# One row fetch per expert pass in a hybrid decoder layer: residual, normed row, gate row and routing weights side by side

**Profile.** One profiled execution on the slowest core, in us unless ns is written; L12 is line 12 of the kernel. 1 busy time (PEld: TensorE's weight loads), 2 busy tenths in 40 slices (PEclk: granted clock), 3 DMA queues, 4 the chain that ended last, 5 costly groups with the idle time before them and its releaser, 6 DMA issues.

```text
span 5477.5 us, 78236 instructions; the slowest of 8 cores (5354.3 to 5477.5 us)
## 1 busy us (share of the span) xinstructions
PE 3220.2 (59%) x23017; PEld 1711.3 (31%) x23017; DVE 2032.3 (37%) x4983; ACT 1652.3 (30%) x2633; POOL 1624.5 (30%) x1376
## 2 busy tenths in 40 slices
PE   3668557775457773667754716455555445555555
PEld 0234334443334442344432402222222222222222
DVE  0236453554434543445544332222223222222323
ACT  0235544443534442444433401111111111111111
POOL 1213141222222221412211223343433333334343
PEclk7889788997778986789975958777777777777777
DMA  9434535434334445321112532342232344323210
GB/s 156 151 61 68 95 104 111 89 88 64 88 107 90 92 86 75 104 77 63 53 34 89 157 92 92 96 151 96 75 119 85 110 141 145 100 87 101 70 34 12
DMA packets 269006, 508.07 MB, mean 93 GB/s; under 512 B 136139, under 2 KB 153291, under 8 KB 251712
## 3 DMA queue, kind: packets, MB, share of 16 engines
q0 software_dynamic: 138240, 266.82, 20.5%
q1 hardware_dynamic: 130368, 236.23, 15.1%
HBM read 933.48 MB, written 168.76 MB: 201 GB/s over the span
## 4 chain that ended last, share of the span: by engine, by line
PE 29%; issue 16%; DVE 15%; another core or an unknown queue 14%; DMA 13%; ACT 6%; POOL 5%; DVEq 1%; SPq 1%; ACTq 0%; POOLq 0%
PE ps L682 6%; PE ps L757 4%; DMA B_wg<-wsc_g,B_widx 4%; PE ps L1380 3%; PE ps L714 2%; ACT A_pT L848 2%; PE ps L1350 2%; POOL A_h2f L1182 2%; DMA A_ot<-od 2%; PE ps L773 2%; PE ps L698 2%; PE ps L673 2%; PE ps L1357 2%; DVE B_tb L1531 1%
## 5 line engine op out<-in xcount | busy, mean ns | idle before, releaser
L1350 PE MATMUL ps<-B_wg,B_xT 128*128 128x512 bf16 x1392 | 467.1, 496 | 968.2 <-DMA B_wg<-wsc_g,B_widx 868.6
L848 ACT ACTIVATE A_pT<-ps 128x1024 bf16<-128x1024 f32 (+3 forms) x768 | 694.9, 914 | 560.7 <-PE ps L698 389.6
L1521 DVE SCALAR_TENSOR_TENSOR B_av<-ps,B_x2g,B_sg 128x512 bf16<-128x512 f32 x174 | 130.1, 748 | 1371.0 <-remote 844.8
L1413 ACT ACTIVATE B_sg<-ps 128x512 bf16<-128x512 f32 x174 | 103.9, 597 | 1659.8 <-PE ps L1350 1194.4
L1350 PEld LDWEIGHTS ps<-B_wg,B_xT 128*128 128x128 bf16 x1392 | 156.2, 117 | 1205.4 <-issue 1122.7
L682 PE MATMUL ps<-A_hT,A_wub 128*128 128x512 bf16 x1664 | 435.0, 408 | 155.4 <-DVE A_rt L1055 82.6
L714 PE MATMUL ps<-A_dv,A_pT 128*128 128x129 bf16 x4352 | 394.9, 235 | 111.1 <-DVE A_pT L1066 50.9
L1585 POOL DMA_INDIRECT B_x2g<-x2d,B_gidx x87 | 86.6, 996 | 1086.5 <-DVE B_yo L1554 1085.2
L1357 PE MATMUL ps<-B_wu,B_xT 128*128 128x512 bf16 x1392 | 373.8, 416 | 7.4 <-DMA B_wu<-wsc_u,B_widx 3.8
L714 PEld LDWEIGHTS ps<-A_dv,A_pT 128*128 128x128 bf16 x4352 | 303.7, 105 | 190.1 <-issue 137.7
L1380 PE MATMUL ps<-B_wd,B_aT 128*128 128x512 bf16 x1392 | 320.1, 384 | 27.2 <-DMA B_wd<-wsc_d,B_widx 20.5
(11 more groups left out here) (189 smaller groups left out, 5453.4 us busy)
## 6 DMA issues: line engine op xcount, KB each, us to landing
A_xs<-x SPq DMA_DIRECT2D x128, 512.0 KB, 4.4
x2d<-A_xs SPq DMA_DIRECT2D x64, 512.0 KB, 4.0
Ada_adst<-w_ada SPq DMA_DIRECT2D x12, 2048.0 KB, 9.4
A_wub<-wsc_in SPq DMA_DIRECT2D x32, 512.0 KB, 4.9
wsc_g<-w_exp POOLq DMA_DIRECT2D x16, 1024.0 KB
wsc_u<-w_exp POOLq DMA_DIRECT2D x16, 1024.0 KB
wsc_d<-w_exp POOLq DMA_DIRECT2D x16, 1024.0 KB
A_xs<-w_out SPq DMA_DIRECT2D x32, 512.0 KB, 4.5
```

The lines of the kernel that those rows point to most:

```text
L848: e.activation(out=dst, in_=src, func=AF.Exp, scale=0.125).then_inc(SEM["act_pr"], 1)
L1350: i_ = e.matmul(bank(x), lhsT=xT[p % 2][:, k, :], rhs=wg[x][:, k * 512:(k + 1) * 512], start=(k == 0), stop=(k == 7))
```

**Timings so far.**

| what | value |
|---|---|
| time, median of 3 runs | 5572.32 us (5468.63 to 5583.3) |
| the profiled execution's own time | 5479.01 us |
| its span, slowest core (core 7) | 5477.5 us |
| spans of the 8 cores | 5354.3 to 5477.5 us |
| PE busy, whole span | 3220.2 us (59%) |
| DVE / ACT / POOL busy, whole span | 37% / 30% / 30% |
| 4000 to 4500 us: PE busy, granted clock | 262.74 us, 0.76 |
| 4000 to 4500 us: DVE / ACT / POOL busy | 136.52 / 80.38 / 192.12 us |
| idle of POOL before the residual fetch (L1585), until the final product (L1554) | 1085.2 us |

**Task.**

```python
x = x + gt1 * mix                       # after attention and output projection
h2 = rmsnorm(x, g_ffn) * (1.0 + sc2) + sh2
y = hierarchical_moe(h2, ...)           # per token: 2 of 16 experts, both in one group of 4
#   a = silu(h @ w_gate[e]) * (h @ w_up[e]);  y += combine[e] * (a @ w_down[e])
x = x + gt2 * y                         # gt2: one row of 1024 per sequence
return rmsnorm(x, g_final)
```

**Change tried.** The rows of x2d become 2562 words wide: residual (1024), normed row in bf16 (512), gate row (1024), routing weights (2). The mixing writes the gate row of its sequence into every token's row. One indexed fetch brings all of it into one of eight row buffers; before there were four buffers of normed rows, five of residuals and four of gate rows. The order of work changes in three places: VectorE takes the final product of pass p-2 between the two products of pass p, ScalarE squares before its second silu, and GpSimd issues the store of pass p-3 before the row fetch of pass p+3. The row buffers are cleared before the wait for the stores of the mixing, and the computation of the gate row's index is dropped.

```diff
-    XW = 1026
+    XW = 2562
-        hg = [rB.alloc(f"hg{i}", [128, D], BF16) for i in range(4)]
-        x2g = [rB.alloc(f"x2g{i}", [128, XW], F32) for i in range(5)]
-        Gg = [rB.alloc(f"Gg{i}", [128, D], F32) for i in range(4)]
+        row = [rB.alloc(f"row{i}", [128, XW], F32) for i in range(8)]
+        x2g = [r[:, 0:D] for r in row]
+        hg = [r[:, D:D + 512].bitcast(BF16) for r in row]
+        Gg = [r[:, 1536:1536 + D] for r in row]
+        wg2 = [r[:, 2560:2562] for r in row]
...
-                    e.dma_start(out=h2d[gt * 128:(gt + 1) * 128, :], in_=hb[hs][:]).then_inc(SEM[f"st_h2{hs}"], 16)
+                    e.dma_start(out=x2d[gt * 128:(gt + 1) * 128, D:D + 512].bitcast(BF16), in_=hb[hs][:]).then_inc(SEM[f"st_h2{hs}"], 16)
+                    e.dma_start(out=x2d[gt * 128:(gt + 1) * 128, 1536:1536 + D], in_=mod_scr[gt // NT:gt // NT + 1, 5 * D:6 * D].partition_broadcast(128)).then_inc(SEM["st_gate"], 16)
...
+                if p >= 2:
+                    square(p - 2)
                 if p < NPASS:
                     silu(p, 1)
-                if p >= 2:
-                    square(p - 2)
...
             for p in range(NPASS + 2):
                 if p < NPASS:
                     act_mul(p, 0)
+                if p >= 2:
+                    final(p - 2)
+                if p < NPASS:
                     act_mul(p, 1)
                 if 1 <= p <= NPASS:
                     gated(p - 1)
-                if p >= 2:
-                    final(p - 2)
...
-            def load_h(p):
-                if p >= 4:
-                    e.wait_ge(SEM["m_xtr"], p - 3)
...
-            def load_x2(p):
-                if p >= 5:
-                    e.wait_ge(SEM["m_yo"], p - 4)
...
-            def load_g(p):
-                if p >= 4:
-                    e.wait_ge(SEM["m_y"], 2 * (p - 3))
...
+            def load_row(p):
+                if p >= 8:
+                    e.wait_ge(SEM["m_yo"], p - 7)
+                e.indirect_dma_start(out=row[p % 8][:], out_offset=None, in_=x2d, in_offset=bass.IndirectOffsetOnAxis(ap=gidx[:, p:p + 1], axis=0),
+                                     bounds_check=lim_tok, oob_is_err=False).then_inc(SEM[f"l_row{p % 8}"], 16)
...
             after_mixing(e)
+            for i in range(8):
+                e.memset(row[i][:], 0.0).then_inc(SEM["m_clr"], 1)
             stored_mixing(e)
...
+                    if x == 0 and p >= 3:
+                        store(p - 3)
                     if x == 0 and p + 3 < NPASS:
-                        load_h(p + 3)
-                        load_x2(p + 3)
-                        load_g(p + 3)
-                if p >= 3:
-                    store(p - 3)
+                        load_row(p + 3)
```

More of the change, by code:

```diff
@@ L111, in build_nc @@
     x2d = nc.dram_tensor("x2d", [NTOK, XW], F32).ap()
-    h2d = nc.dram_tensor("h2d", [NTOK, D], BF16).ap()
     tab = nc.dram_tensor("tab", [NP * RS + 128, 1], F32).ap()
@@ L214, in build_nc @@
         gidx = rB.alloc("gidx", [128, NPASS], I32)
-        gsel = rB.alloc("gsel", [128, NPASS], I32)
         wif = rB.alloc("wif", [128, 2, NPASS], F32)
@@ L218, in build_nc @@
         mch = rB.alloc("mch", [128, (NP - 1) * NPASS], F32)[:]
-        bigt = Gg[0][:, 0:12 * NK]
+        bigt = mch[:, 0:12 * NK]
         idrow = tb[:, 0:128]
-        tokf = tb[:, 128:128 + NPASS]
-        tokg = tb[:, 256:256 + NPASS]
         ps = [st.enter_context(nc.psum_tensor(f"ps{i}", [128, 1024], F32)) for i in range(4)]
@@ L240, in build_nc @@
                "dve_mask", "dve_of", "dve_ss", "dve_osb", "dve_osw", "dve_res", "dve_d2", "dve_h2T", "dve_lgT", "dve_lg",
-               "dve_route", "dve_route1", "dve_route2", "dve_msum", "dve_idx", "dve_wab", "st_wab",
+               "dve_route", "dve_route1", "dve_route2", "dve_msum", "dve_idx", "dve_wab", "st_wab", "st_gate",
                "pool_ms", "pool_hb", "pool_rope", "pool_wob", "pool_h2", "mix_done")
@@ L1301, in mix_sp @@
                     e.wait_ge(SEM["dve_wab"], 2 * (seq + 1))
-                    e.dma_start(out=x2d[seq * S:(seq + 1) * S, D:D + 2].rearrange("(t p) c -> p t c", p=128),
+                    e.dma_start(out=x2d[seq * S:(seq + 1) * S, 2560:2562].rearrange("(t p) c -> p t c", p=128),
                                 in_=wab[:, seq * NT:(seq + 1) * NT, :]).then_inc(SEM["st_wab"], 16)
-        signal("l_mc", "l_idrow", "m_chain", "m_rowq", "m_idT", "m_gidx", "m_gsel", "m_widx", "m_clr",
+        signal("l_mc", "l_idrow", "m_chain", "m_rowq", "m_idT", "m_gidx", "m_widx", "m_clr",
                "m_xtr", "m_xT", "m_g", "m_sg", "m_u", "m_av", "m_atr", "m_aT", "m_dn", "m_y", "m_z", "m_ss", "m_rs", "m_yo", "l_gfin")
-        signal(*[f"l_hg{i}" for i in range(4)], *[f"l_x2{i}" for i in range(5)], *[f"l_G{i}" for i in range(4)],
+        signal(*[f"l_row{i}" for i in range(8)],
                *[f"st_out{i}" for i in range(2)], *[f"l_w{w}{i}" for w in "gud" for i in range(2)], "l_wfirst0", "l_wfirst1")
@@ L1326, in stored_mixing @@
             e.wait_ge(SEM["st_wab"], 16 * NSEQ)
+            e.wait_ge(SEM["st_gate"], 16 * NTT)
             e.wait_ge(SEM["l_wcast"], 16 * 3 * NE)
@@ L1331, in xtr @@
                 pv = bank(6).bitcast(BF16)
-                e.wait_ge(SEM[f"l_hg{p % 4}"], 16 * (p // 4 + 1))
+                e.wait_ge(SEM[f"l_row{p % 8}"], 16 * (p // 8 + 1))
                 if p >= 1:
@@ L1335, in xtr @@
                 for k in range(8):
-                    i_ = e.transpose(out=pv[:, k * 128:(k + 1) * 128], in_=hg[p % 4][:, k * 128:(k + 1) * 128], identity=ident_b[:])
+                    i_ = e.transpose(out=pv[:, k * 128:(k + 1) * 128], in_=hg[p % 8][:, k * 128:(k + 1) * 128], identity=ident_b[:])
                 i_.then_inc(SEM["m_xtr"], 1)
@@ L1386, in moe_pe @@
             e.transpose(out=bank(0)[:, 0:128], in_=idrow, identity=ident_f[:]).then_inc(SEM["m_idT"], 1)
-            e.wait_ge(SEM["m_gsel"], 1)
+            e.wait_ge(SEM["m_gidx"], 1)
             xtr(0)
@@ L1426, in square @@
                     e.wait_ge(SEM["m_ss"], p)
-                e.activation(out=junk3[:], in_=x2g[p % 5][:, 0:D], func=AF.Square, scale=1.0 / 32, accum_out=stat[:, 12 + p % 2:13 + p % 2]).then_inc(SEM["m_ss"], 1)
+                e.activation(out=junk3[:], in_=x2g[p % 8], func=AF.Square, scale=1.0 / 32, accum_out=stat[:, 12 + p % 2:13 + p % 2]).then_inc(SEM["m_ss"], 1)
             after_mixing(e)
@@ L1455, in tables @@
                 e.wait_ge(SEM["l_mc"], 16 * 4)
-                e.wait_ge(SEM["m_clr"], 1)
                 for hf in range(2):
@@ L1502, in tables @@
                 e.tensor_copy(out=gidx[:], in_=bank(0)[:, 0:NPASS]).then_inc(SEM["m_gidx"], 1)
[L1503 to L1512, removed]
             def act_mul(p, x):
@@ L1517, in act_mul @@
                 e.wait_ge(SEM["m_sg"], n + 1)
-                e.wait_ge(SEM[f"l_x2{p % 5}"], 16 * (p // 5 + 1))
+                e.wait_ge(SEM[f"l_row{p % 8}"], 16 * (p // 8 + 1))
                 if p >= 2:
                     e.wait_ge(SEM["m_atr"], p - 1)
-                e.scalar_tensor_tensor(out=av[p % 2][x][:], in0=bank(2 + x), scalar=x2g[p % 5][:, D + x:D + x + 1], in1=sg[x][:],
+                e.scalar_tensor_tensor(out=av[p % 2][x][:], in0=bank(2 + x), scalar=wg2[p % 8][:, x:x + 1], in1=sg[x][:],
                                        op0=ALU.mult, op1=ALU.mult).then_inc(SEM["m_av"], 1)
             def gated(p):
-                e.wait_ge(SEM[f"l_G{p % 4}"], 16 * (p // 4 + 1))
+                e.wait_ge(SEM[f"l_row{p % 8}"], 16 * (p // 8 + 1))
                 if p >= 1:
@@ L1530, in gated @@
                     e.wait_ge(SEM["m_dn"], 2 * p + half + 1)
-                    e.tensor_tensor(out=tb[:, hs], in0=bank(4 + half), in1=Gg[p % 4][:, hs], op=ALU.mult).then_inc(SEM["m_y"], 1)
+                    e.tensor_tensor(out=tb[:, hs], in0=bank(4 + half), in1=Gg[p % 8][:, hs], op=ALU.mult).then_inc(SEM["m_y"], 1)
                 e.wait_ge(SEM["m_y"], 2 * p + 2)
-                e.tensor_tensor(out=x2g[p % 5][:, 0:D], in0=tb[:], in1=x2g[p % 5][:, 0:D], op=ALU.add).then_inc(SEM["m_z"], 1)
+                e.tensor_tensor(out=x2g[p % 8], in0=tb[:], in1=x2g[p % 8], op=ALU.add).then_inc(SEM["m_z"], 1)
             def final(p):
@@ L1553, in final @@
                     e.wait_ge(SEM[f"st_out{p % 2}"], 16 * (p // 2))
-                e.scalar_tensor_tensor(out=yo[p % 2][:], in0=x2g[p % 5][:, 0:D], scalar=y, in1=gfin_bc[:], op0=ALU.mult, op1=ALU.mult).then_inc(SEM["m_yo"], 1)
+                e.scalar_tensor_tensor(out=yo[p % 2][:], in0=x2g[p % 8], scalar=y, in1=gfin_bc[:], op0=ALU.mult, op1=ALU.mult).then_inc(SEM["m_yo"], 1)
             after_mixing(e)
@@ L1572, in moe_pool @@
             e.reg_mov(lim_w, NE * 128 - 1)
-            gates = mod_scr.rearrange("q (i d) -> (q i) d", d=D)
             outr = out.rearrange("q s d -> (q s) d")
-            def load_h(p):
-                if p >= 4:
-                    e.wait_ge(SEM["m_xtr"], p - 3)
```

(18 more changed lines are left out.)

**Predicted.** Buffers and GpSimd's in-order queue bound the expert loop, then TensorE. From 5,479 us, 861 saved and 25 added for gate-row stores give about 4,640, plus some 20 for the middle run: 4,660 us, between 4,520 and 4,860.

**After the run.** The edit saved 14.5% of the run time.

The changed kernel took 4679.31 us (median of 4 runs, 4652.21 to 4685.92) against 5520.48 us for the kernel before (4 runs, 5463.83 to 5583.3). The ratio of the undisturbed runs is 0.8551, with a 95% interval of 0.8493 to 0.8609: faster by 14.5%. In some runs of a kernel the cores of one die show a lower granted clock and end some per cent later; runs that are not so, nor over 1.5% longer than the kernel's fastest, are called undisturbed.

What follows compares the result with a forecast made beforehand.

Steps and rivals of the forecast that it cites:

- The ring, and that it is cut: Expert loop: final product frees a residual buffer, GpSimd's fetches follow, TensorE idles 9.83 us; eight buffers remove the wait.
- Which buffers held it: Expert loop: held by five residual buffers and an in-order GpSimd queue, not by any engine.
- The number of transfers: Expert loop: GpSimd issues 8 transfers a pass in place of 10, about 1.27 us each: 10.2 us.
- 15 us a pass: Expert loop: mean pass after the change, against 24.9 us before; 87 passes save 9.9 us each.
- a pass of 13.9 us: Expert loop: pass from 3301.81 to 3315.70, before the buffers filled, read as the pass with TensorE binding.
- allowance for changes of weights: Expert loop: passes that change weights move 3 MB or more on top; 4.8 MB are 15.4 us.
- VectorE's 9.5 us a pass: Expert loop: VectorE has about 9.5 us of work in a pass; TensorE is what binds next.
- 25 us for the gate rows: Mixing: gate row written out for each of 64 token tiles, 34 MB more of stores, costs 25 us.
- The sum: Whole kernel: 5,479 us with 861 us saved and 25 us added gives about 4,640; predicted 4,660 us.
- 861 us: Expert loop: the saving of 87 passes at 9.9 us each.
- The range: Whole kernel: measured time between 4,520 and 4,860 us.

**Why the prediction was right, and where its terms were off.**

The main cause: the expert loop was a ring through the buffers, and eight row buffers cut it. A pass took 24.1 us as the mean of the cores before the change. The fetch three passes ahead waited for the last consumer of its buffer, it stood in GpSimd's in-order queue ahead of the second gate weights, TensorE stood idle until those landed, and the consumer waited for TensorE. Deeper buffers alone (eight for the residual, eight for the gate row, all else as before) brought the time from 5,367 to 4,714 us (the fastest runs, side by side), and a pass to 15.1 us in a slower run, the one with a profile (13.8 to 14.0 us on four of its cores). The wide fetch alone, with five buffers and the old order, left it at 23.3 us and 5,374 us. With both, in the old order, it is 13.0 us and a median of 4,505 us. The new order is therefore not needed.

- **The ring, and that it is cut: right.** The forecast was that the fetch would wait for a product long done. In the changed kernel no row fetch waits, and TensorE's idle time before the gate products fell from 968.2 to 61.3 us.
- **Which buffers held it: incomplete.** The prediction named the five residual buffers. The four gate buffers held a second ring inside the first. With eight residual buffers alone a pass still took 18.0 us, and the gate fetch waited 6.36 us for the gated products. On core 5 that edit saved 23.9 - 17.2 = 6.7 us. The trace of before lets one price it: the gate fetch started 7.95 us after the end of the gated products, behind the final product and the residual fetch, and with eight residual buffers 0.76 us after it. That is 7.2 us off the ring, near the 6.7 us saved. The change was spared this because its gate row shares the row buffer.
- **The number of transfers: right in size, wrong in weight.** Eight issues for ten, at about 1.27 us each, are 2.5 us a pass, and the prediction let TensorE bind in either case. With eight buffers and three fetches GpSimd was the limit: 13.7 us for ten transfers with hardly a pause, on a core where TensorE, at a clock of 0.95, was busy for 85% of the time. One wide fetch in place of three, with the earlier clear and without the gate index, was worth some 110 us of span, although the mixing grew.
- **15 us a pass: right on the core that set the time, for another reason.** It was built from a pass of 13.9 us and an allowance for changes of weights. The slowest core took 15.0 us, but four of the eight took 12.6 us, under the assumed floor. The 13.9 us were read from a pass "before the buffers filled" and were no floor: they held a wait of 2.48 us for weights, and the gate buffers had filled by then (lines below). The rest is 11.4 us at the upper clock. On the four cores at 12.6 us TensorE was busy for 90% of the time, so it does bind there, as forecast. What made the slowest core slow is not in the sum: late wake-ups, below.
- **VectorE's 9.5 us a pass: more than the profile has.** It was busy for 136.52 us in 500 us, or 20.1 passes, so 6.8 us a pass; the gaps between its chained steps come on top. It was not the limit at either size.
- **25 us for the gate rows: too small by half.** The mixing's last instruction on GpSimd started at 3186 us as the mean of the cores before and at 3239 us after. In one series the two kernels with the wide rows and old order ended it at 3223 and 3230 us, the two with deeper buffers only at 3159 and 3174 us. So the mixing grew by 50 to 60 us. Both added traffic and the rows' new stride are in that number; they were not taken apart. The first final product comes only 40 us later, as the start of the expert stage got some 12 us shorter.
- **The sum.** 861 us were to be saved in the loop of the slowest core; it fell from 2140.8 to 1289.6 us, by 851 us, and its first final product came 56 us later. Cores 4 to 7 saved 968 to 1,054 us there. The range held, but partly because two misses cancelled: the cores without late wake-ups were faster than assumed, and the core that counts was held up by something unforeseen. That was luck: when the changed kernel was run four times more, the fastest run took 4480.28 us, below the range of 4,520 to 4,860 us (median 4690.37 us).

The gate buffers' ring stands in the trace of the kernel before, in the very pass from which the 13.9 us were read:

```profile
3303.53 1.40 POOL L1591 DMA_INDIRECT B_Gg<-mod_scr,B_gsel  x1 [5.05 <-DVE B_tb L1531]
...
3305.20 1.00 POOL L1596 DMA_INDIRECT B_wg<-wsc_g,B_widx  x1 [0.27 <-issue]
...
3308.80 1.89 PE L1350 MATMUL ps<-B_wg,B_xT 128*128 128x512 bf16 x8 [2.48 <-DMA B_wg<-wsc_g,B_widx]
```

The gate fetch (L1591) waited for the gated products (B_tb), and TensorE waited 2.48 us for the weights issued behind it. In the steady loop, 700 us later, the gate fetch starts 7.95 us after the second half of the gated products has ended (4036.52):

```profile
4035.83 0.69 DVE L1531 TENSOR_TENSOR B_tb<-ps,B_Gg 128x512 f32<-128x512 f32 x1 [0.54 <-PE ps L1380]
...
4044.47 0.97 POOL L1591 DMA_INDIRECT B_Gg<-mod_scr,B_gsel  x1 [0.27 <-issue]
```

The final product moved up brought nothing that these runs can show once the buffers were deep (the fastest runs took 4480.28 us with it and 4473.18 us without), and whether it cost some tenths of a us a pass stays open. Alone, on the shallow buffers, the new order brought a pass to 17.8 us as the mean and 16.5 us on the cores at the higher clock.

The Trainium skill, "Perfetto Trace Analysis", section "DMA Optimizations", says that balancing the transfers over the engines that can issue them may help where the issuing engine looks busy with slices and is the bottleneck. GpSimd was so with eight buffers and three fetches, full for 774 of 800 us on one core, and here the answer that was measured is to issue fewer. To spread them was not tried.

**What to carry to other kernels.**

Look for the in-order queue in which a fetch far ahead stands before a transfer needed soon: one shallow buffer then stalls everything behind it, though no engine is full. Count every buffer kind on the ring, because cutting one uncovers the next, and price each by the stretch between the two consumers that free them, with the issues that stand between. Fewer transfers are worth their issue time only once the issuing engine has no waits left.

**What the runs showed of the hardware.**

**Late wake-ups.** On cores 2 and 3 of the changed kernel's profile, instructions start microseconds after the one that releases them has ended, and the profile then names a "remote" releaser. The timeline of core 3 and then of core 7, for the copy of the transposed activations (ACT, L1419) behind its transposes (PE, L1367):

```profile
3921.75 0.61 PE L1367 MATMUL ps<-P_ident_b,B_av 128*128 128x128 bf16 x8
...
3927.03 1.01 ACT L1419 COPY B_aT<-ps 128x1024 bf16<-128x1024 bf16 x1 [6.09 <-remote]
```

```profile
3906.43 0.61 PE L1367 MATMUL ps<-P_ident_b,B_av 128*128 128x128 bf16 x8
...
3907.19 1.01 ACT L1419 COPY B_aT<-ps 128x1024 bf16<-128x1024 bf16 x1 [1.57 <-PE ps L1367]
```

The copy starts 4.67 us after the transposes end on core 3, and 0.15 us on core 7. Of the waits, the list of core 3 from 3500 to 4300 us (idle us that ended so, times, longest) names "remote" at several places; the second fence is the same copy on core 7, whose list has no "remote" at all:

```profile
ACT B_aT L1419 <- remote: 168.8, 25, 13.8
...
POOL B_wg L1573 <- remote: 106.2, 31, 4.2
ACT B_sg L1413 <- remote: 102.1, 23, 9.3
```

```profile
ACT B_aT L1419 <- PE ps L1367: 105.4, 62, 3.5
```

Core 3 made 52 passes while core 7 made 62. Cores 2 and 3 ended last in all four first runs of the changed kernel, and cores 0 and 1 had such waits too, but fewer. When it was run again it was cores 4 and 5 in the profiled run (14.9 and 15.2 us a pass, against 12.5 on core 2) and no pair in the fastest one. Before the change it was cores 6 and 7, with 0.6 to 1 us a pass more than the others. In the dense loop they cost 2.4 to 2.7 us a pass on the worst core of the changed kernel, and with eight residual and eight gate buffers in three fetches 3.8 us (17.6 us on core 1, 13.8 us on core 7). What causes them was not tried and stays open.

**Issue time does not follow the row's size.** A GpSimd fetch by index took 0.97 us for 128 rows of 4 KB, 1.01 us for rows of 2 KB and 1.02 us for rows of 10 KB; weight fetches of 8 KB rows mostly took 1.00 us, and most of those skip the transfer (70 passes moved 182.18 MB before the change, of which 129 MB were rows and stores, where six full weight fetches a pass would be 440 MB). Each is followed by 0.27 us. The Trainium skill, "DMA: Bandwidth & Descriptors", section "Specifications", puts the first byte on this path at about 1 us. The issuing instruction is of that length here, 1.00 us; when the first byte moved, these traces do not tell.

**The rate of the queue.** 1.3 MB fetches moved at 332 GB/s of busy time and the three smaller ones at 314 GB/s (182.18 MB in 32.2% of 1,800 us), in a queue that also carried the same weights. The Trainium skill, the same page, section "Measured (HBM→SBUF, 128 partitions, SWDGE, issued from GpSimd)", has 341 GB/s at 1 MB, with the other core of the pair idle. Here, with all eight cores at work, the wide fetches' queue comes within 3% of it while busy.
